# HGRN's first three projection tiles moved into RWKV's last head pair, and the merge's first RWKV branch products moved into HGRN's last head

**Trace summary.** One profiled execution on the slowest core, in us unless ns is written; L12 is line 12 of the kernel. 1 busy time (PEld: TensorE's weight loads), 2 busy tenths in 40 slices (PEclk: granted clock), 3 DMA queues, 4 the chain that ended last, 5 costly groups with the idle time before them and its releaser, 6 DMA issues. The chain is left out here.

```text
span 4408.8 us, 101635 instructions
## 1 busy us (share of the span) xinstructions
PE 4100.5 (93%) x47537; PEld 2411.9 (55%) x47537; DVE 1296.9 (29%) x2603; ACT 535.2 (12%) x1064; POOL 228.1 (5%) x490
## 2 busy tenths in 40 slices
PE   5999999999999997999999789999959999999995
PEld 2676777677677765777777545544433333333331
DVE  1133352533525332344455521111131112112112
ACT  1022222221212221011111000000110000000001
POOL 1010101101011011000000000000000000000000
PEclk7899999999999998999999899999979999999997
DMA  9221121211112112212121058852269999999997
GB/s 356 67 60 48 54 59 40 64 48 54 50 49 64 46 55 67 59 51 61 51 61 51 22 201 290 272 203 62 77 245 368 384 386 400 391 390 396 390 390 275
DMA packets 414712, 734.05 MB, mean 166 GB/s; under 512 B 16270, under 2 KB 259284, under 8 KB 391380
## 3 DMA queue, kind: packets, MB, share of 16 engines
q1 hardware_dynamic: 405364, 686.12, 43.4%
q0 software_dynamic: 8928, 41.43, 3.3%
HBM read 686.59 MB, written 40.89 MB: 165 GB/s over the span
## 5 line engine op out<-in xcount | busy, mean ns | idle before, releaser
L550 PE MATMUL psR<-hT,slot 128*128 128x320 f32 x3584 | 1033.9, 441 | 6.8 <-PEq L346 6.2
L550 PEld LDWEIGHTS psR<-hT,slot 128*128 128x128 f32 x3584 | 663.7, 190 | 276.5 <-issue 17.6
L1170 PE MATMUL psH<-hT,slot 128*128 128x320 f32 x1536 | 428.7, 437 | 18.7 <-PEq L55 18.7
L1170 PEld LDWEIGHTS psH<-hT,slot 128*128 128x128 f32 x1536 | 289.3, 191 | 135.6 <-issue 20.9
L1170 PE MATMUL psH<-hT,whg 128*128 128x320 f32 x1024 | 283.4, 433 | 0.0
L1461 PE MATMUL psM<-branches,slot 128*128 128x512 f32 x512 | 265.6, 601 | 8.3 <-PEq L55 8.3
L1170 PEld LDWEIGHTS psH<-hT,whg 128*128 128x128 f32 x1024 | 192.4, 190 | 77.1
L2055 DVE SCALAR_TENSOR_TENSOR slot<-slot,psE 128x512 f32<-128x512 f32 (+1 forms) x32 | 16.3, 551 | 584.9 <-ACT slot L2015 584.9
L612 PEld LDWEIGHTS psR<-X 32*32 32x32 f32 x12160 | 132.0, 107 | 81.1 <-issue 80.3
L968 DVE TENSOR_TENSOR X<-X,psR 128x160 f32<-128x160 f32 x128 | 41.1, 321 | 456.5 <-ACT X L844 384.3
L612 PE MATMUL psR<-X 32*32 32x32 f32 (+1 forms) x12160 | 154.1, 200 | 13.3 <-issue 13.2
(11 more groups left out here) (376 smaller groups left out, 4734.7 us busy)
## 6 DMA issues: line engine op xcount, KB each, us to landing
slot<-in_w_in SPq DMA_DIRECT2D x83, 1024.0 KB, 5.8
hT<-in_ada_w SPq DMA_DIRECT2D x64, 1024.0 KB, 8.3
hT<-in_moe_w_gate SPq DMA_DIRECT2D x48, 1024.0 KB, 19.6
branches<-in_moe_w_up SPq DMA_DIRECT2D x48, 1024.0 KB, 18.7
mergedT<-in_moe_w_gate SPq DMA_DIRECT2D x45, 1024.0 KB, 20.7
mergedT<-in_moe_w_down SPq DMA_DIRECT2D x40, 1024.0 KB, 20.3
hT<-in_moe_w_down SPq DMA_DIRECT2D x40, 1024.0 KB, 20.3
branches<-in_moe_w_down SPq DMA_DIRECT2D x40, 1024.0 KB, 23.4
```

The source lines that it names most:

```text
L550: mm = nc.tensor.matmul(ps[:, 2 * (n % 2) + h, 0:HALF], w[n % SLOTS][:, k, :], S["hT"][:, k, h * HALF:(h + 1) * HALF], start=(k == 0), sto ...
L1170: mm = nc.tensor.matmul(ps[:, b + h, 0:HALF], w[i][:, k, :], S["hT"][:, k, h * HALF:(h + 1) * HALF], start=(k == 0), stop=(k == KT - 1))
```

**Starting point.**

| what | value |
|---|---|
| time, median of 3 runs | 4411.61 us (4410.52 to 4414.44) |
| the profiled execution | 4410.6 us, span 4408.8 us |
| granted TensorE clock, mean | 0.967 |
| PE (matmul) busy | 4100.5 us, 93% |
| PEld (weight load) busy | 2411.9 us, 55% |
| DVE / ACT / POOL busy | 1296.9 / 535.2 / 228.1 us |
| HBM over the span | 165 GB/s |

**Task.**

```python
def _layer(x, cond, s_rw, s_hg, grid, lb, p):
    mod = jax.nn.silu(cond) @ p['ada_w'] + p['ada_b']
    sh1, sc1, gt1, sh2, sc2, gt2 = jnp.split(mod[:, None, :], N_MOD, axis=-1)
    h = _rmsnorm(x, p['norm1_g']) * (1 + sc1) + sh1
    w_in = p['w_in']
    pr = h @ w_in[:, :RW_COLS]
    ph = h @ w_in[:, RW_COLS:RW_COLS + HG_COLS]      # q, f_f, f_b, i, g of HGRN
    pg = h @ w_in[:, RW_COLS + HG_COLS:]             # merge gates
    out_r, srf, srb = _rwkv7_branch(pr, s_rw[:, 0], s_rw[:, 1], grid, p)
    out_h, shf, shb = _hgrn2_branch(ph, s_hg[:, 0], s_hg[:, 1], lb, p)
    gate_r, gate_h = jnp.split(jax.nn.sigmoid(pg.astype(jnp.float32)), 2, axis=-1)
    merged = gate_r * (out_r @ p['w_br_rwkv']) + gate_h * (out_h @ p['w_br_hgrn'])
    x = x + gt1 * (merged.astype(x.dtype) @ p['w_out'])
    ...
```

**Modification.** RWKV's list of projection tiles is three longer: in the last pair, the three tiles that used to be the next pair's r, k, v are HGRN's q, f_f and f_b of head 0. ScalarE copies them into `raw`, which now lies in a buffer (`spare`) that outlives the stage, and the three slots are reloaded with the same kinds of head 1. HGRN starts with two tiles instead of five, and reads the first three from `raw`. In HGRN's last head, `branch` makes the 8 RWKV products of the merge's output tiles 0 and 1 into PSUM banks 0 to 3, two steps after each of six gram steps, and the rest behind the state sums and the outputs; the PSUM buffer is shared by both stages, and the merge leaves those products out. Scratch tiles of several stages move into `spare` to make room.

```diff
-            return GATE0 + (4 * r + i) * P if i < 4 else (i - 4) * RW_DIM + (r + 1) * P
-        TILES = 3 + 7 * PAIRS - 3
+            if i < 4:
+                return GATE0 + (4 * r + i) * P
+            return HG0 + (i - 4) * HG_DIM if r == PAIRS - 1 else (i - 4) * RW_DIM + (r + 1) * P
+        TILES = 3 + 7 * PAIRS
...
-                c = HG0 + i * HG_DIM
+                c = HG0 + i * HG_DIM + P
...
-                if not last:
-                    take_raw(first_gate(r) + 4, 0, r + 1)
+                take_raw(first_gate(r) + 4, 0, r + 1)
...
-        o1, rt, osq = sb("o1", [P, T]), sb("hrt", [P, T]), sb("osq", [P, T])
+        o1, rt, osq = (S["raw"][:, i, :] for i in range(3))
+        HAVE = 3
...
-        ps = ctx.enter_context(nc.psum_tensor("psH", [P, 8, 512], F32))
+        ps = S["psB"]
...
-            for n in range(HKINDS, 2 * HKINDS):
+            for n in range(HKINDS + HAVE, 2 * HKINDS):
...
-            done = [0]
+            done = [HAVE * TILE]
...
+            begun = [0]
+
+            def branch(count):
+                for p in range(begun[0], begun[0] + count):
+                    j, k = divmod(p, PAIRS)
+                    if p == 0:
+                        W("raw_taken", TILES)
+                        pe.wait_ge(S["outr_in"], 16)
+                    if k == 0:
+                        pe.wait_ge(S["mg_in"][j], 32)
+                    lhsT = S["slots"][j][:, k, :]
+                    nc.tensor.matmul(ps[:, j, :], lhsT, S["br"][:, 0, k, 0:NS], start=(k == 0), stop=(k == PAIRS - 1))
+                    nc.tensor.matmul(ps[:, 2 + j, 0:NP], lhsT, S["br"][:, 0, k, NS:T], start=(k == 0), stop=(k == PAIRS - 1))
+                    begun[0] = p + 1
...
-            fill(HKINDS * TILE)
+            pe.sem_inc(sem("projected"), HAVE)
+            fill((HKINDS - HAVE) * TILE)
             for r in range(HG_HEADS):
...
                     gram(l + 1, ks[l % 2], qs[l % 2]).then_inc(sem("grams"), 1)
                     fill(14)
+                    if r == HG_HEADS - 1 and l:
+                        branch(2)
...
                 fill(8)
+                if r == HG_HEADS - 1:
+                    branch(2)
...
                 fill(8)
+                if r == HG_HEADS - 1:
+                    branch(AHEAD * PAIRS - begun[0])
                 W("o_squares", r + 1)
...
                     n = HKINDS * r + i
-                    W("projected", n + 1)
+                    if n >= HAVE:
+                        W("projected", n + 1)
                     if r:
                         W("raw_free", r)
-                    src = half_view(ps, 2 * (n % 2))
+                    src = half_view(ps, 2 * (n % 2)) if n >= HAVE else as_halves(S["raw"][:, i, :])
...
+AHEAD = 2
...
+        branches = lambda j, g: 2 * j + g + 1 - min(j + 1, AHEAD)
+        SAMPLE = lambda j, g: ps[:, j % 2 + 4 * g, :]
+        PROMPT = lambda j, g: ps[:, 2 + j % 2, g * NP:(g + 1) * NP]
...
                 for g in range(2):
-                    if j == 0:
-                        pe.wait_ge(S["outr_in"], 16)
+                    if j < AHEAD and g == 0:
+                        continue
                     for k in range(PAIRS):
...
-                    dve.wait_ge(s_branch, 2 * j + g + 1)
+                    if g or j >= AHEAD:
+                        dve.wait_ge(s_branch, branches(j, g))
...
+                nc.sbuf_tensor("spare", [P, D], F32) as spare:
+            S["hT"], S["slots"], S["spare"] = hT, [w0, w1, w2], spare
+            S["raw"] = spare[:, 0:3 * T].rearrange("p (a t) -> p a t", a=3)
...
+                S["psB"] = sums.enter_context(nc.psum_tensor("psB", [P, 8, 512], F32))
```

More of the change, by code:

```diff
@@ L76, in stage_modulation @@
         ssq, std, rstd = sb("ssq", [P, TT]), sb("std", [P, TT]), sb("rstd", [P, TT])
-        th = sb("th", [P, 2 * KT])
+        th = S["spare"][:, 1024:1024 + 2 * KT]
         ring = [sb(f"ada{i}", [P, KH, 512]) for i in range(RING)]
-        part = [sb(f"part{i}", [P, 512]) for i in range(2)]
+        spare = S["spare"]
+        part = [spare[:, 512 * i:512 * i + 512] for i in range(2)]
         cond, pick = S["cond"], S["pick"]
@@ L349, in stage_lora @@
         w = S["slots"]
-        raw = sb("rawlora", [P, 3, T])
+        raw = S["raw"]
         cl = sb("clora", [P, 3])
@@ L419, in stage_rwkv @@
         w = S["slots"]
-        raw, mix = sb("raw", [P, 3, T]), sb("mix", [P, 3, T])
+        raw, mix = S["raw"], sb("mix", [P, 3, T])
         kk, kds, ysum, outr = (sb(n, [P, T]) for n in ("kk", "kds", "ysum", "outr"))
@@ L805, in _ @@
             for r in range(PAIRS):
-                last = r == PAIRS - 1
                 W("derived", r + 1)
@@ L869, in _ @@
                 A(ysum[:, :], ps[:, 6:8, :].rearrange("p a n -> p (a n)")[:, 0:T], ACT.Copy).then_inc(sem("y_taken"), 1)
-                if not last:
-                    take_raw(first_gate(r) + 5, 1, r + 1)
+                take_raw(first_gate(r) + 5, 1, r + 1)
                 W("y_centred", r + 1)
@@ L875, in _ @@
                 A(as_halves(t5[:, :]), half_view(ps, 6), ACT.Sqrt, scale=1.0 / L, bias=C["eps"][:, 1:2]).then_inc(sem("ln_root"), 1)
-                if not last:
-                    take_raw(first_gate(r) + 6, 2, r + 1)
+                take_raw(first_gate(r) + 6, 2, r + 1)
         @block.vector
@@ L1166, in fill @@
                     if k2 == 0:
-                        pe.wait_ge(w_in[i], 16 * (r + 1))
+                        pe.wait_ge(w_in[i], 16 * (r if i < HAVE else r + 1))
                         if n >= 2:
@@ L1396, in stage_merge @@
         m1, m2 = (S["slots"][2][:, 5 * i:5 * i + 5, :].rearrange("p k n -> p (k n)") for i in range(2))
-        part = [sb(f"mpart{i}", [P, 512]) for i in range(2)]
+        spare = S["spare"]
+        part = [spare[:, 512 * i:512 * i + 512] for i in range(2)]
         piece = [S["hT"][:, :, :].rearrange("p k t -> p (k t)")[:, i * 2048:(i + 1) * 2048].rearrange("p (k n) -> p k n", k=KQ)
                  for i in range(RING)]
-        wideb = [sb(f"adab{i}", [P, 512]) for i in range(2)]
+        wideb = [spare[:, 1024:1536], S["slots"][2][:, 10:14, :].rearrange("p k n -> p (k n)")]
         GATES = {0: ("g1b", 0), 1: ("g1b", 1), 2: ("g1b", 2), 3: ("g1b", 3), 12: ("g2b", 0), 13: ("g2b", 1), 14: ("g2b", 2), 15: ("g2b", 3)}
@@ L1404, in stage_merge @@
         cond, pick, ptab, modT = S["cond"], S["pick"], S["ptab"], S["modT"]
-        ps = ctx.enter_context(nc.psum_tensor("psM", [P, 8, 512], F32))
+        ps = S["psB"]
         s_w = S["mg_in"]
@@ L1412, in stage_merge @@
         block = ctx.enter_context(nc.Block())
-        SAMPLE = lambda j, g: ps[:, 3 * (j % 2) + g, :]
-        PROMPT = lambda j, g: ps[:, 3 * (j % 2) + 2, g * NP:(g + 1) * NP]
+        branches = lambda j, g: 2 * j + g + 1 - min(j + 1, AHEAD)
+        SAMPLE = lambda j, g: ps[:, j % 2 + 4 * g, :]
+        PROMPT = lambda j, g: ps[:, 2 + j % 2, g * NP:(g + 1) * NP]
         @block.sync
@@ L1421, in _ @@
                 if j >= SLOTS:
-                    sp.wait_ge(s_branch, 2 * (j - SLOTS) + 2)
+                    sp.wait_ge(s_branch, branches(j - SLOTS, 1))
                     merge_weights(sp, I, S, j)
@@ L1511, in _ @@
                 nc.vector.scalar_tensor_tensor(out=th[s][:, :, NS:T], in0=th[s][:, :, NS:T], scalar=1.0,
-                                               in1=ps[:, 3 * (j % 2) + 2, 0:2 * NP].rearrange("p (g n) -> p g n", g=2),
+                                               in1=ps[:, 2 + j % 2, 0:2 * NP].rearrange("p (g n) -> p g n", g=2),
                                                op0=ALU.add, op1=ALU.mult).then_inc(s_m, 1)
@@ L1536, in stage_out_norm @@
         rows = S["br"].rearrange("p g r t -> p (g r t)").rearrange("p (t n) -> p t n", t=TT)
-        prod = [sb(f"prod{i}", [P, 512]) for i in range(2)]
+        spare = S["spare"]
+        prod = [spare[:, 512 * i:512 * i + 512] for i in range(2)]
         wr, part = sb("wr", [P, KT, 32]), sb("rpart", [P, P])
-        diag, junk = sb("diag", [P, P]), sb("junk2", [P, 512])
+        diag, junk = sb("diag", [P, P]), spare[:, 1024:1536]
         ssq, var, root, rstd = sb("ssq2", [P, TT, NG]), sb("var2", [P, TT]), sb("root2", [P, TT]), sb("rstd2", [P, TT])
@@ L1828, in stage_experts @@
         xg = [sb(f"xg{i}", [P, KT, M]) for i in range(2)]
-        yrow = [sb("yrow0", [P, D]), S["slots"][2][:, :, :].rearrange("p k n -> p (k n)")]
+        yrow = [S["spare"], S["slots"][2][:, :, :].rearrange("p k n -> p (k n)")]
         room = S["slots"][1][:, :, :].rearrange("p k n -> p (k n)")
@@ L2176, in build_layer @@
         with nc.sbuf_tensor("hT", [P, KT, T], F32) as hT, nc.sbuf_tensor("slot0", [P, KT, P], F32) as w0,\
-                nc.sbuf_tensor("slot1", [P, KT, P], F32) as w1, nc.sbuf_tensor("slot2", [P, KT, P], F32) as w2:
-            S["hT"], S["slots"] = hT, [w0, w1, w2]
+                nc.sbuf_tensor("slot1", [P, KT, P], F32) as w1, nc.sbuf_tensor("slot2", [P, KT, P], F32) as w2,\
```

(6 more changed lines are left out.)

**Estimate beforehand.** TensorE was taken to bound both places, its work moving to where it waits. First part -28 us, second part -9, sum -37: 4374.5 us, range 4362 to 4388; faster by over 0.2% 0.94.

**Effect.** Faster: a run takes 0.61% less time than it did.

| | before | after |
|---|---|---|
| time, median of 4 runs | 4411.67 us (4410.52 to 4414.44) | 4383.62 us (4379.61 to 4385.91) |
| ratio, 95% interval | | 0.9939 (0.9927 to 0.9951), 28.0 us less |
| the profiled execution, span | 4408.8 us | 4384.1 us (execution 4385.91 us) |
| mean granted clock | 0.967 | 0.971 |
| PE busy | 4100.5 us, 93% | 4103.0 us, 94% |

A forecast was written before the change was run, and what follows sets the result against it.

The forecast's parts named there:

- The last pair: RWKV's last pair: gains just under 54.5 us of HGRN tiles against 41.5 us idle, so becomes 16 us longer.
- about 8 were said to be out of reach: RWKV's last pair: about 8 us of idle time, the branch store and the barrier behind it, cannot be filled.
- The strongest way to a slower time: Last pair's fill delays its serial scan as much as it saves; cold last head stretches 30 us, weights late: 4425 us.
- HGRN's opening: HGRN's start: next two weight tiles, issued only then, land after 8.7 us at the median, uncovered: about 7 us waiting.
- The cold clock: HGRN's start: 3 us of cold clock move to the tiles that remain there.
- The last head and the merge: HGRN's last head and the merge: 16 steps taken out save 17 us, less two costs of 4 us; net -9.
- the two terms of cost: 4 us for a longer last head, and 4 us in the merge for modulation slices reached before their pieces landed.
- The first four terms: First part: HGRN loses 54.5 us; pair 16 longer, weight waiting 7, cold clock 3; net given as -28.

**Why the prediction was right, and which term was not.**

The kernel got 28.0 us faster (4411.67 to 4383.62 us, ratio 0.9939, interval 0.9927 to 0.9951) where 37 us were forecast. The main cause is as forecast: TensorE's work moved from stretches that it bounds into stretches in which it waited. Moving HGRN's three tiles into RWKV's last pair alone gave 18.6 us (13 to 28), moving the merge's RWKV steps into HGRN's last head alone 11.1 us (7 to 15).

**The last pair, forecast 16 us longer: right.** It has 54.5 us of tiles more, and HGRN's stage begins 16.4 us later. TensorE's idle time in it was real room: busy 134.5 of 176 us at a clock of 0.87 before, 181.6 of 192.5 at 0.99 after. Of the idle time, 7.9 us stayed at the pair's end, where about 8 were said to be out of reach. The strongest way to a slower time, that the tiles would delay the pair's serial scan as much as they save and the last head would stretch by 30 us, did not come about.

**HGRN's opening, forecast 7 us of waiting for weights: wrong, and the one step that failed.** The prediction said that the next two weight tiles land 8.7 us after their issue and that nothing covers this any more. The stall was 16.7 us, and weights did not set it: they had landed 7.5 us (median) after their issue. The tiles that moved out had also been covering GpSimd's building of the masks, 14.2 us, which reaches TensorE through three engines: VectorE's first operation waits for the masks, ScalarE's first tanh for VectorE, and TensorE's first tile for ScalarE's reads of two of the moved tiles. That last wait protects PSUM banks which the moved tiles no longer use. With that wait alone taken away, TensorE began 6.0 us into the stage and the kernel was 39.7 us faster than before (ratio 0.9912, interval 0.9895 to 0.9928). With that wait kept and only VectorE's wait for the masks put three operations later, it began 6.1 us into the stage and the ratio was 0.9914, beside 0.9939 for the changed kernel on the same chip. In both, a weight transfer ended the idle time: the forecast's 7 us were about right for the weights, and the sum missed the larger of two things that run side by side. No term allowed for this; the time fell within the range of 4362 to 4388 us because the range was 26 us wide. The chain could be read in the trace before the change: VectorE's first operation of the stage started 14.2 us in, released by GpSimd.

The Trainium skill, "DMA: Bandwidth & Descriptors", section "Anatomy of one DMA — SWDGE (gpsimd) path", puts a transfer on GpSimd's path at about 2 us fixed plus its bytes at 436 GB/s; an estimate from it for a 1 MB tile is 4.4 us. SyncE issues the tiles here, and they were slower: the two issued singly ahead of HGRN's start landed after 5.7 us (median) in the changed kernel, and with nothing else to wait for TensorE began 6.0 us after the issue of the first of two.

**The cold clock, forecast 3 us that move to the two remaining tiles: about right.** These two took 36.9 us; a tile at full clock takes 17.2 us (ScalarE's reads of them are 17.2 us apart), so 2.4 us were lost.

**The last head and the merge, forecast 9 us: 10.4 by the two traces, 11.1 with this part alone.** The total is right in part by luck, for the two terms of cost were each off and about cancelled. The head was to be 4 us longer, because two steps would not fit a gap at half clock. It was 0.9 us longer: only the first two steps ran slow (2.08 and 1.91 us for the wide product), all others at 1.02 to 1.13 us. Other traces put even this in doubt: the head took 61.7 to 63.0 us in all five with the steps, and 60.8 and 63.7 in the two without. The merge was to lose 4 us to modulation pieces that had not landed. It lost about 6, 3.4 us of waits and the rest to products that ran at half speed behind them; in a second trace of the same kernel these products ran at full speed, and it lost 3.9.

**The sum.** (The first four terms, -54.5, 16, 7 and 3, make -28.5, which the prediction rounds to -28.) The waiting at HGRN's start was 16.7 us instead of 7, the rest of the terms differ by under 2 us together, and 37 became 29 by the trace at the merge's third output tile; 28.0 was measured. What is left is not resolved: four executions of the changed kernel spread over 6 us, and the stages behind the output projection alone took from 1267.5 to 1273.3 us in seven traces.

**What to carry to other kernels.**

Work taken from the start of a stage uncovers everything that it ran beside, not only the load one has in mind: list every engine's chain from the stage's start to the first thing that the remaining work waits for, and take the longest. Look at each wait of the moved loop for what it protects: one that guarded a buffer which the moved tiles no longer use cost about 10 us here, a quarter of what the change could give. Room shown as idle time of the limiting engine was worth nearly its length here: 54.5 us of tiles went into a pair with 41.5 us of idle time and made it 16.4 us longer.

**What the runs showed of the hardware.**

TensorE can fall to half speed behind a wait of under 2 us, but it need not. These are windows of the kernel after, in the merge's first two tiles, before, in and after the two waits for modulation pieces:

```profile
core 0: us, PE busy (x) PEld busy (x) DVE busy (x) ACT busy (x) POOL busy (x), PEclk, DMA share, GB/s
2549.00:2556.00 7.00, 7.00 (x32) 3.56 (x30) 0.73 (x2) 0.00 (x0) 0.00 (x0) 1.00 1.03 369
2558.50:2565.00 6.50, 4.30 (x17) 0.90 (x18) 0.69 (x1) 0.37 (x1) 0.00 (x0) 0.55 1.04 388
2566.50:2574.00 7.50, 7.50 (x30) 4.15 (x29) 0.00 (x0) 0.00 (x0) 0.00 (x0) 1.00 1.05 378
```

The granted clock was 1.00, then 0.55 on average around waits of 1.65 and 1.54 us, then 1.00 again; eight products took 1.06 us ahead of the waits and 1.93 us behind each. These are the two levels, 2.4 and 1.2 GHz. The Trainium skill, "TensorE: Matmul & The Clock Gate", section "What's actually happening", gives these as the gate's cold and warm states, and the rows agree. A second execution of the same kernel shows waits as long with no slow products behind them:

```profile
2568.17 1.07 PE L1498 MATMUL psB<-hT,cond 128*32 128x512 f32 x8 [1.65 <-DMA hT<-in_ada_w]
2570.87 1.06 PE L1498 MATMUL psB<-hT,cond 128*32 128x512 f32 x8 [1.64 <-DMA hT<-in_ada_w]
```

What decides between the two was not found. The slice of the modulation with its waits took 9.3 us in the first, 7.5 us in the second, and 3.6 us in the kernel before, which did not wait.

The other way round, steps put into the gaps of the last head raised the clock there. These are its first 30 us in the kernel before and in the kernel after:

```profile
2500.00:2530.00 30.00, 6.48 (x251) 5.02 (x249) 26.05 (x58) 1.90 (x3) 0.00 (x0) 0.61 0.29 75
2480.95:2510.95 30.00, 17.46 (x283) 10.69 (x281) 26.06 (x58) 1.90 (x3) 0.00 (x0) 0.77 0.29 75
```

With the other part of the change alone, so without these steps, the clock was 0.60 there; with them, 0.77 to 0.83 in four further traces.
